# Two-block model, one core: four of the eight half loads of the last expert quad's second weights move from SyncE's DMA queue to ScalarE's

### What does this kernel compute?

```python
e_id = g_idx[:, None].astype(jnp.int32) * EXPERTS_PER_GROUP + e_loc.astype(jnp.int32)   # 2 of 32 experts per row
...
def expert_block(args):
    xb, e = args
    hid = jax.nn.silu(xb @ w1[e]) * (xb @ w3[e])
    return hid @ w2[e]
...
out = jnp.zeros((T + 1, D), ys.dtype).at[tok].add(ys)[:T]
```

### What was edited?

`last_load` moves out of SP's program and takes the queue as an argument. SP keeps experts 0 and 2 of the last quad, with one wait, in the order half 0 of 0, half 0 of 2, half 1 of 0, half 1 of 2. ScalarE issues half 0 of expert 1 ahead of the last quad's work (it waits for the same count of `block_used` as SP did), and, after its existing wait for the last quad's `w1` and ahead of the Silu, half 0 of expert 3 and half 1 of experts 1 and 3.

```diff
+        def last_load(queue, x, half):
+
+            e, at = NE - GRP + x, slice(half * NB, (half + 1) * NB)
+            src = A["w2_2"][0].rearrange("e d f -> (e d) f")[e * DE:(e + 1) * DE].rearrange("(p k) n -> p k n", p=P)
+            dst = moe_slot(MOE_BLOCKS - GRP + x).rearrange("p (k n) -> p k n", k=4)
+            queue.dma_start(dst[:, :, at], src[:, :, at]).then_inc(sem(f"last{half}_full"), 16)
+
...
@@ -579,11 +579,10 @@
                 for j in range(NSLOT + GRP, MOE_BLOCKS - GRP):
                     slot_free(j, before)
                     expert_load(j)
-                for x in range(GRP):
-                    slot_free(MOE_BLOCKS - GRP + x, before)
-                    last_load(x, 0)
-                for x in range(GRP):
-                    last_load(x, 1)
+                slot_free(MOE_BLOCKS - GRP, before)
+                for half in range(2):
+                    for x in range(0, GRP, 2):
+                        last_load(sp, x, half)
...
@@ -1786,7 +1785,14 @@
             def quad_of_experts(n, last_quad):
+                if last_quad:
+                    act.wait_ge(sem("block_used"), n * QB + B_MOE)
+                    last_load(nc.scalar, 1, 0)
                 act.wait_ge(sem("block_used"), n * QB + (B_MOE + GRP))
+                if last_quad:
+                    last_load(nc.scalar, 3, 0)
+                    for x in range(1, GRP, 2):
+                        last_load(nc.scalar, x, 1)
                 a(SGU, PS[:, 4, :], ACT.Silu).then_inc(sem("ex_silu"), 1)
```

More of the change, by code:

```diff
@@ L559, in slot_free @@
                 sp.wait_ge(sem("block_used"), before + (B_MOE + (j - NSLOT) // GRP * GRP + GRP))
[L561 to L566, removed]
             def round_loads(first, before, r):
```

### What does the profiler show before the change?

How to read it: one execution, slowest core, us unless ns; L and a number is a source line. 1 busy time by engine, 2 the same in 40 slices (tenths; PEclk the granted TensorE clock), 3 DMA queues, 4 the chain that set the end, 5 groups by cost and what they waited for, 6 DMA issues and landing times.

```text
span 1399.3 us, 15830 instructions
## 1 busy us (share of the span) xinstructions
PE 1222.7 (87%) x6637; PEld 801.9 (57%) x6637; DVE 686.4 (49%) x914; ACT 255.7 (18%) x531; POOL 59.9 (4%) x75
## 2 busy tenths in 40 slices
PE   8999999999999999999999999999566663755647
PEld 5889849994456676997445888655222221312212
DVE  6699326668865854666998674914110100101001
ACT  2432312230012321231002242212100010000000
POOL 1005200000000011000001200000000000000000
PEclk9999999999999999999999999999887787877878
DMA  9543335458963334546993543499999999999997
GB/s 355 174 148 122 121 135 183 165 182 320 349 229 123 120 120 152 180 152 218 354 352 131 177 148 134 145 427 399 431 426 428 428 428 428 428 427 428 428 424 263
DMA packets 95402, 377.04 MB, mean 269 GB/s; under 512 B 7744, under 2 KB 8416, under 8 KB 83424
## 3 DMA queue, kind: packets, MB, share of 16 engines
q1 hardware_dynamic: 94736, 373.88, 69.0%
q0 software_dynamic: 576, 2.10, 0.4%
q10 hardware_dynamic: 16, 0.00, 0.0%
HBM read 374.92 MB, written 1.05 MB: 269 GB/s over the span
## 4 chain that ended last, share of the span: by engine, by line
PE 67%; DMA 22%; DVE 9%; issue 1%; ACT 1%; SPq 0%; DVEq 0%; POOL 0%; ACTq 0%
PE PS L790 15%; PE PS L1050 13%; DMA arena<-in_w 9%; PE PS L1098 8%; DMA weights<-in_w 8%; PE PS L869 7%; PE PS L1325 6%; DMA proj_rows<-in_w 4%; PE PS L771 4%; PE PS L1367 3%; DVE proj_rows L2217 2%; PE PS L1086 2%; PE PS L722 2%; PE PS L827 2%; PE PS L1018 1%
## 5 line engine op out<-in xcount | busy, mean ns | idle before, releaser
L790 PE MATMUL PS<-weights,arena 128*128 128x256 f32 x816 | 183.4, 380 | 1.3 <-ACT proj_rows L1424 1.3
L1325 PE MATMUL PS<-weights,x_rows 128*32 128x512 f32 x368 | 132.2, 719 | 43.7 <-DMA proj_rows<-in_w 21.9
L790 PEld LDWEIGHTS PS<-weights,arena 128*128 128x128 f32 x816 | 153.4, 190 | 25.6 <-issue 3.4
L1098 PE MATMUL PS<-weights,arena 128*128 128x512 f32 x384 | 167.7, 592 | 0.3 <-DVE proj_rows L2189 0.3
L1325 PE MATMUL PS<-arena,x_rows 128*32 128x512 f32 x336 | 124.0, 719 | 48.2 <-DMA weights<-in_w 25.6
L2593 DVE TENSOR_TENSOR x_rows<-x_rows,PS 128x512 f32<-128x512 f32 x8 | 8.3, 1043 | 276.7 <-PE PS L1325 276.7
L1098 PEld LDWEIGHTS PS<-weights,arena 128*128 128x128 f32 x384 | 72.7, 190 | 91.5 <-issue 91.5
L1325 PE MATMUL PS<-proj_rows,x_rows 128*32 128x512 f32 x240 | 79.9, 716 | 42.8 <-DMA arena<-in_w 22.4
L1050 PE MATMUL PS<-arena,weights 128*128 128x128 f32 x896 | 106.9, 275 | 0.0
L1050 PEld LDWEIGHTS PS<-arena,weights 128*128 128x128 f32 x896 | 103.4, 192 | 0.0
L869 PE MATMUL PS<-weights,arena 128*128 128x512 f32 x224 | 97.1, 592 | 0.0
(11 more groups left out here) (362 smaller groups left out, 1725.6 us busy)
## 6 DMA issues: line engine op xcount, KB each, us to landing
weights<-in_mlp_w SPq DMA_DIRECT2D x32, 2048.0 KB, 8.5
arena<-in_w SPq DMA_DIRECT2D x32, 2048.0 KB, 34.8
weights<-in_w SPq DMA_DIRECT2D x32, 2048.0 KB, 34.2
proj_rows<-in_w SPq DMA_DIRECT2D x16, 2048.0 KB, 34.1
weights<-in_w_in SPq DMA_DIRECT2D x10, 2048.0 KB, 7.9
weights<-in_ev_w_in SPq DMA_DIRECT2D x9, 2048.0 KB, 8.8
proj_rows<-in_w_ada SPq DMA_DIRECT2D x16, 1024.0 KB, 10.4
early_weights<-in_w SPq DMA_DIRECT2D x8, 2048.0 KB, 34.1
```

The lines of the kernel that those rows point to most:

```text
L790: last = mm(at, lhs[:, k, :], rhs[:, k, :], start=(first and k == 0), stop=(k == 3), skip_group_check=not first)
L1098: last = mm(PS[:, bank, :], lhs[:, k0 + i, rows], rhs[:, i, :], start=(g == 0 and i == 0), stop=(g == NGRP - 1 and i == 1))
L1325: last = mm(PS[CAP * x:CAP * (x + 1), 4 + kind, :], XG[:, k, CAP * x:CAP * (x + 1)], w[:, k, :], start=(k == 0), stop=(k == KT - 1), tile_ ...
```

### How fast was the old version?

| | |
|---|---|
| median of 3 runs | 1400.68 us (1400.67 to 1401.43) |
| the profiled execution | 1401.09 us |
| its span (first to last instruction) | 1399.3 us |
| mean granted TensorE clock | 0.94 of full speed |
| busy: PE, DVE, ACT, POOL | 87%, 49%, 18%, 4% |
| DMA: moved, mean rate | 377.04 MB, 269 GB/s |

### Faster or slower?

The kernel needs nearly the same time, 0.26% more.

The changed kernel takes 1404.01 us in the median of 20 runs (1402.04 to 1405.88), the kernel before 1400.31 (1398.97 to 1402.53, 20 runs): **+3.70 us, a ratio of 1.0026 with a 95% interval of 1.0020 to 1.0033**. Forecast were 1404.8 and slower by over 0.2%. The profiled execution took 1404.38 us, with a span of 1402.5 and a clock of 0.94, as before.

The account below looks back on a forecast made before the run. The landing of the last `w3` load was taken to set the end, with a fixed 32.7 us after it. Terms of 2.7 and 1.4 summed to +4.1 us, median 1400.68 to 1404.8, range 1400.2 to 1408.0.

Parts of the forecast that it names:

- The bound: At the end: the last `w3` load (matrix 91) lands at 1366.63, then a fixed 32.7 us follows.
- Half 0 of expert 1, +2.7: On ScalarE's queue from 1334.75: its 32 packets per engine alternate with q1's and set the last `w3` load back 2.7 us.
- the two neighbours: Trace rows on a second queue: instruction fetches served in between, against GpSimd's load at 185.80, held 2.6 us behind q1.
- The later three, +1.4: Half loads issued after the last `w1` matmuls: 16.6 q1 packets each share a turn with one of theirs, 1.4 us.
- the signs that the prediction named: In the changed profile: as many q10 as q1 packets from 1336 to 1346, first half load landing near 1359.
- The Silu and SP's stall, nothing: Three issues ahead of the Silu hide in 19.5 us of cover; SP's held-up issues cost nothing with engines full.
- The half loads still end near 1388: Same bytes, so half 1 of `w2`, wanted at 1392.7, waits for nothing; its 0.6 us margin becomes 4.7.
- More than every other packet: First rival, chance 0.17: queues take turns by whole pieces, +8.1 us, or share by time, +10.9 us.
- the estimate of +5.6: Sum if ScalarE's turn were 17 of the 2 KB runs against 9 of SP's, making the second term 2.9 us.
- its second rival: Not slower: the second queue comes last on the engines, costing 0 to 1.6 us; chance 0.28.
- Last in line: ScalarE's packets wait behind what engines accepted from q1, time 1400.7 to 1402.3; chance 0.28.
- Faster: Third rival, chance 0.03: `w2` loads flow better over two queues, 428 for 387 GB/s, giving 1400.7 or 1400.

Follow-up runs that it names:

- e1: Changed kernel with the later three half loads given back to SP, only half 0 of expert 1 on ScalarE; 1403.01 against 1400.35 us for the kernel before.
- e6: Half 0 of expert 1 alone issued early, by GpSimd's software queue, the rest on SP; 1403.30 us, +2.95 against the kernel before.
- e3: Changed kernel with ScalarE issuing all four half loads only after the last `w3` load has landed; 1401.99 us, +1.64 against the kernel before.
- e2: Changed kernel with half 0 of expert 1 given back to SP, only the later three half loads on ScalarE; 1402.34 us, +1.99 against the kernel before.
- e4: Kernel before with the last `w3` load itself on ScalarE's queue and all half loads on SP; 1399.96 us, -0.39, ratio 0.9996.

### Why was the prediction right?

**The bound.** "The landing of matrix 91 sets the end, and what comes after it is a fixed 32.7 us": the profile shows 31.9, 0.8 us less by the clock of the `w3` matmuls. The landing was forecast for 1370.7 and came at 1370.65; so close a hit is luck, since in that profile matrix 83 had landed 1.24 us earlier than before and the last engine ended matrix 91 late.

**Half 0 of expert 1, +2.7.** e1 measured +2.66 in the median and +2.65 on matrix 91. One packet from each queue in turn was right, as 259 against 257 packets show directly, and so was the price: 2.65 us for 32 packets is 0.083 each, against 0.085. The choice between the two neighbours was right too: ScalarE's queue is served in between, as the instruction fetches of the earlier trace rows were. But GpSimd's load, which was set against it, turned out to be no contrary case: it starts late and then alternates too (e6).

**The later three, +1.4.** This term was too large by its start. I took 1 us from issue to first packet; under load it is 3.8 in the changed kernel (1335.22 to 1339.05), and at least that in e3. So q1 had 3 us or 5 packets fewer left when q10 came in: (1366.6 - 1339) / 0.615 = 45 turns in place of 32 + 16.6, 45 x 0.085 = 3.8 us in place of 4.1. With that, and the first load's packets lasting until the later ones join, the sum is 3.8, against 3.70 in the median (interval 2.8 to 4.6) and 3.65 in the mean over the engines. The forecast's 4.1 lies inside the interval too, so the times alone would not have shown this error; the packets do. The same error shows in the signs that the prediction named. From 1336 to 1346 q10 has 176 packets to q1's 265 and not as many, since it starts only at 1339, and ScalarE's first half load lands at 1361.5, 26.3 us after its issue, where 1359 and 23 to 25 us were forecast. It hit the `w1` matmuls: forecast to start 1.5 us later, they start 1347.1 - 1326.15 = 20.95 us after matrix 83's landing, 1.0 us later than before's 1347.3 - 1327.39.

**The Silu and SP's stall, nothing.** As forecast: the Silu at 1357.89 has 20 us of cover, and SP's fewer stalls gave nothing.

**"The half loads still end near 1388", no wait.** Right for this change, but only because its order suits it. e2 and e3 show waits of 2.0 and 2.6 us at half 0, a place that the prediction priced at zero without working it out: it looked at the margin of half 1 alone.

**The rivals.** More than every other packet: excluded by the counts, and with it the estimate of +5.6 from turns of 17 against 9. (The prediction places that sum in its second rival; it lies between the forecast and the first.) Last in line: excluded by e1, and its evidence, the 2.6 us of the earlier trace rows, was start-up, by e6. Faster: nothing of it seen. A rate gain by two queues didn't show: from 1374 to 1384 us of the changed trace both queues together move 2.38 + 1.42 MB, 380 GB/s, and in the kernel before q1 alone moves 377 in the same stretch.

### What carries over to other kernels?

A second queue to loaded DMA engines was here not a second lane but a right to every other packet: what is issued on it overtakes all that stands on the first, at the price of one of its packets per packet of the first. So put on it only what is wanted earlier than the backlog, never what is wanted later, and see that the landing which the compute waits for has no stranger ahead of it. No run here gained by a second queue; e4, which used it for a load that is wanted, came out equal. SP being held up at issue is no sign of loss as long as the engines are full. The only gain measured, 1 to 2 us, came with larger runs and less work behind the last landing, changed together.

### What was not expected of the hardware?

- A queue that had been empty moved nothing for 3.5 to 4.1 us while the engines were loaded by another. From issue to first packet, in the traces: ScalarE's 3.8 us in the changed kernel, 3.9 in e1 and e2, 3.5 in e4, 4.1 in e3. It made little difference whether 16 KB or 2 KB packets stood before it (2 KB in e3), so it is no fixed number of packets. GpSimd's load took 3.8 us at 185.80 and 1.3 us at 526.04, with SP's queue empty.
- Turns are by packet. On SP's and ScalarE's queues a packet was as large as the contiguous run, 2 or 16 KB here; GpSimd's were 4 KB for the same runs of 2 KB. So the same 1 MiB overtook in 26 us by ScalarE and in 16.9 us by GpSimd. A load with larger packets takes a larger share of the engines from its neighbour; the whole delay of the neighbour was the same, 2.7 us.
- The 16 engines end one load up to 5 us apart (1361.6 to 1366.6 for matrix 91 before), so the last step alone can move a single profile's reading by 1.6 us (after's +5.26 against +3.65 by the mean).
